# Eighteen rotating weight slots and a written-out expert program on TensorE in a hybrid decoder step

**Trace summary.** How to read it: one execution, slowest core, us unless ns; L and a number is a source line. 1 busy time by engine, 2 the same in 40 slices (tenths; PEclk the granted TensorE clock), 3 DMA queues, 4 the chain that set the end, 5 groups by cost and what they waited for, 6 DMA issues and landing times.

```text
span 1112.1 us, 13670 instructions
## 1 busy us (share of the span) xinstructions
PE 1075.6 (97%) x5237; PEld 443.4 (40%) x5237; DVE 349.0 (31%) x652; ACT 191.0 (17%) x310; POOL 15.0 (1%) x39
## 2 busy tenths in 40 slices
PE   6999999999999999999999999999999899999996
PEld 5758553333333333333333333333333233333332
DVE  5855331122222222222222222222221322222224
ACT  3453211111111111111011111111111011111112
POOL 3100000000000000000000000000000000000000
PEclk9999988999999999999999999999998899999999
DMA  9661736999999999999999999999999999999994
GB/s 311 242 186 47 265 151 284 424 426 426 426 428 427 427 425 426 427 425 427 425 427 427 425 423 426 427 427 426 427 428 425 425 425 426 426 427 426 426 423 176
DMA packets 54062, 425.30 MB, mean 382 GB/s; under 512 B 7391, under 2 KB 14166, under 8 KB 21274
## 3 DMA queue, kind: packets, MB, share of 16 engines
q1 hardware_dynamic: 53368, 424.67, 92.0%
q0 software_dynamic: 512, 0.26, 0.1%
q10 hardware_dynamic: 162, 0.09, 0.0%
HBM read 422.69 MB, written 2.35 MB: 382 GB/s over the span
## 4 chain that ended last, share of the span: by engine, by line
PE 67%; DMA 31%; DVE 1%; issue 1%; ACT 0%; SPq 0%; DVEq 0%
DMA raw<-in_w_gu 30%; PE ps L1384 29%; PE ps L1398 12%; PE ps L1108 6%; PE ps L1405 5%; PE ps L1364 4%; PE ps L1266 3%; PE ps L1427 2%; PE ps L1154 1%; PE ps L1371 1%; DMA wv<-in_w_in 1%; PE ps L1444 1%; PE ps L1420 1%; PE ps L1325 0%; PE ps L1290 0%
## 5 line engine op out<-in xcount | busy, mean ns | idle before, releaser
L1384 PE MATMUL ps<-raw,xT 128*64 128x512 f32 x2048 | 466.5, 601 | 17.9 <-DMA raw<-in_w_gu 14.2
L1384 PEld LDWEIGHTS ps<-raw,xT 128*64 128x64 f32 x2048 | 141.5, 138 | 311.4 <-issue 280.4
L1398 PE MATMUL ps<-raw,actT 128*64 128x512 f32 x992 | 218.3, 592 | 0.0
L1001 DVE TENSOR_TENSOR hS<-ps,bguT 128x512 f32<-128x512 f32 x64 | 41.2, 686 | 360.0 <-PE ps L1427 359.3
L1027 DVE TENSOR_TENSOR yacc<-ps,yacc 128x1024 f32<-128x1024 f32 x93 | 108.1, 1218 | 137.2 <-PE ps L1405 137.2
L1398 PEld LDWEIGHTS ps<-raw,actT 128*64 128x64 f32 x992 | 71.2, 137 | 141.2 <-issue 141.0
L616 ACT ACTIVATE xr<-ps 128x512 f32<-128x512 f32 x32 | 19.1, 597 | 403.0 <-PE ps L1364 401.4
L1405 PE MATMUL ps<-yS,GT 64*128 64x512 f32 x372 | 88.2, 606 | 0.0
L1364 PE MATMUL ps<-u,sel 128*64 128x512 f32 x372 | 85.1, 592 | 0.0
L988 DVE TENSOR_TENSOR sel<-slot_no,pos 128x192 f32<-128x192 f32 x32 | 11.5, 358 | 154.8 <-PE ps L1364 154.8
L1405 PEld LDWEIGHTS ps<-yS,GT 64*128 64x128 f32 x372 | 33.3, 186 | 54.4 <-issue 54.4
(11 more groups left out here) (307 smaller groups left out, 550.3 us busy)
## 6 DMA issues: line engine op xcount, KB each, us to landing
raw<-in_w_gu SPq DMA_DIRECT2D x128, 2048.0 KB, 21.0
raw<-in_w_down SPq DMA_DIRECT2D x128, 1024.0 KB, 22.5
wv<-in_w_in SPq DMA_DIRECT2D x3, 2048.0 KB, 13.7
raw<-in_w_in SPq DMA_DIRECT2D x2, 2048.0 KB, 21.6
wv<-in_w_out SPq DMA_DIRECT2D x1, 4096.0 KB, 14.0
wv<-in_state_gla SPq DMA_DIRECT2D x8, 128.0 KB, 2.4
wv<-v_rows SPq DMA_DIRECT2D x4, 256.0 KB, 5.3
out_gla_s<-wv SPq DMA_DIRECT2D x8, 128.0 KB
```

The lines of the kernel that those rows point to most:

```text
L1001: dve.tensor_tensor(hS[:, n, :].rearrange("p (k s) -> p k s", k=8), turned[:, n], bguT[:, 8 * n:8 * n + 8, bass.ds(e_of(i - 1), 1)].broadc ...
L1384: last = pe.matmul(ps[S * w:S * w + S, n, :], xT[:, k % 4, k // 4, :], raw[:, k, col:col + 512], start=(k == 0), stop=(k == KD - 1))
L1398: last = pe.matmul(ps[S * w:S * w + S, bank, :], acts[:, k, :], weights[:, col:col + 512], start=(k == 0), stop=(k == KD - 1))
```

**Starting point.**

| | before |
|---|---|
| median of 3 runs | 1112.66 us |
| profiled execution, its own time | 1113.86 us |
| its span | 1112.1 us |
| TensorE busy | 1075.6 us, 97% |
| DMA, mean over the span | 382 GB/s, 425.30 MB |
| chain that ended last | PE 67%, DMA 31% |
| instructions fetched (queues q8 and q14) | 0.28 MB |

**Computes.**

```python
h = h + jnp.concatenate([out_a, out_b], axis=-1) @ w_out
u2 = _rmsnorm(h, g_ffn)
h = h + _moe(u2.reshape(B * T, D), w_router, b_router, w_gu, b_gu, w_down, b_down).reshape(B, T, D)
...
def expert_block(args):
    tok, e = args
    xb = u_pad[tok]
    gu = xb @ w_gu[e] + b_gu[e]
    gate = jnp.minimum(gu[:, :D_FF], SWIGLU_LIMIT)
    lin = jnp.clip(gu[:, D_FF:], -SWIGLU_LIMIT, SWIGLU_LIMIT)
    act = (lin + 1.0) * gate * jax.nn.sigmoid(SWIGLU_ALPHA * gate)
    return act @ w_down[e] + b_down[e]
```

**Change tried.** The weight memory becomes one tensor, `mem`, of which the first eighteen megabytes are nine pairs of slots. The six new slots lie where the mixer has its projection weights (`wv`, which holds `wout` too), so they come free when the mixer's output projection is done. The expert-stage tensors are packed behind them. A piece has no place of its own any more: the places of an expert's pieces move on by six pairs of nine with every expert. SyncE's loads are written out for experts 2 to 23 (`ahead`), with waits that name the piece whose place is taken; from expert 24 on (`in_turn`) the waits are again those of before. Of the second expert, three gate and linear pieces (6 MB) are loaded ahead of the output projection's end, the fourth and half of the first expert's down weights (4 MB together) right after it, the other half (2 MB) when the first piece has been used. TensorE's passes are written out, one after the other, since each has other addresses; VectorE and ScalarE keep their loops. `g_final` is loaded before the last down weights and not after them, and the result is written in place in `yacc`.

```diff
+    NSLOT = 18
+    EXTRA = NV - NE + 1
...
-        raw = sb(ctx, "raw", [P, NPIECE, 2048])
+        mem = sb(ctx, "mem", [P, NPIECE * 2048 + 23792])
+        raw = mem[:, 0:NSLOT * 2048].rearrange("p (s n) -> p s n", n=2048)
+        pairs = mem[:, 0:NSLOT * 2048].rearrange("p (s n) -> p s n", n=4096)
...
+        wv = region(0, 3, KD, 512)
+        uT = region(12288, KD, NT)
...
+        hT = region(12288, KD, NT)
+        guS = region(12288, D)
...
-        gfin = raw[:, 8, 0:D]
-        yout = flat(raw[:, 9:11, :])[:, 0:TC * D].rearrange("p (c d) -> p c d", c=TC)
-        junk = raw[:, 4, 0:D]
+        bdn = gff[0:NE, :]
+        GTd = region(21984, 4 * TC * NE)[0:NE, 0:TC * P]
+
+        gfin = gff
+        junk = u2[:, 0, :]
...
+        def pair_of(e, p):
+
+            n = (e * 6 + 7 + p // 2) % (NSLOT // 2) if e > 0 else p // 2
+            return pairs[:, n, :]
+
+        def half_of(e, p):
+
+            n = (e * 6 + 8 + (p - 8) // 2) % (NSLOT // 2)
+            return pairs[:, n, 2048 * (p % 2):2048 * (p % 2) + 2048]
+
+        def end_half(p):
+
+            return pair_of(NE - 1, GU[(p - 8) // 2])[:, 2048 * (p % 2):2048 * (p % 2) + 2048]
...
-            def piece(p, i, first=False):
-
-                if not first:
+            def gate_linear(p, i, e):
+
+                src = A["w_gu"][0, bass.ds(e_of(i), 1), p * P:(p + 2) * P, :].rearrange("e (p k) n -> p (e k) n", p=P)
+                load(pair_of(e, p).rearrange("p (k n) -> p k n", k=2), src, f"piece_in{p}")
+
+            def down(p, i, e):
+
+                r = (p - 8) * 2 * P
+                src = A["w_down"][0, bass.ds(e_of(i), 1), r:r + 2 * P, :].rearrange("e (p k) n -> p (e k) n", p=P)
+                load(half_of(e, p).rearrange("p (k n) -> p k n", k=2), src, f"piece_in{p}")
+
+            def landed(p, n):
+
+                sp.wait_ge(sem(f"piece_in{p}"), 16 * n)
+
+            for p in GU[1:]:
+                gate_linear(p, 0, 0)
+            for p in GU[:3]:
+                landed(p, 1)
+                gate_linear(p, 1, 1)
+            landed(GU[3], 1)
+            sp.wait_ge(sem("out_done"), 5)
+            gate_linear(GU[3], 1, 1)
+            down(DN[0], 0, 0)
+            down(DN[1], 0, 0)
+            sp.wait_ge(sem("used0"), 1)
+            down(DN[2], 0, 0)
+            down(DN[3], 0, 0)
+            sp.wait_ge(sem("u2_ready"), 3)
+            load(bdn, A["b_down"][0], "bdn_in")
+
+            def ahead(e):
+
+                landed(GU[0], e)
+                sp.wait_ge(sem("used2" if e == 2 else "used6"), 1 if e == 2 else e - 1)
+                gate_linear(GU[0], e, e)
+                landed(GU[1], e)
+                sp.wait_ge(sem("used4" if e == 2 else "used9"), 1 if e == 2 else e - 2)
+                gate_linear(GU[1], e, e)
+                landed(GU[2], e)
+                sp.wait_ge(sem("used6" if e == 2 else "used11"), 1 if e == 2 else e - 2)
+                gate_linear(GU[2], e, e)
+                landed(GU[3], e)
+                sp.wait_ge(sem("used0"), e)
+                gate_linear(GU[3], e, e)
+                for p in DN:
+                    landed(p, e - 1)
+                    sp.wait_ge(sem("used2" if p < DN[2] else "used4"), e)
+                    down(p, e - 1, e - 1)
+
+            def in_turn(i, e):
+
+                for p in GU:
                     sp.wait_ge(sem(f"used{p}"), i)
-                e = e_of(i)
-                if p in GU:
-                    src = A["w_gu"][0, bass.ds(e, 1), p * P:(p + 2) * P, :].rearrange("e (p k) n -> p (e k) n", p=P)
-                    load(raw[:, p:p + 2, :], src, f"piece_in{p}")
-                else:
-                    r = (p - 8) * 2 * P
-                    src = A["w_down"][0, bass.ds(e, 1), r:r + 2 * P, :].rearrange("e (p k) n -> p (e k) n", p=P)
-                    load(raw[:, p, :].rearrange("p (k n) -> p k n", k=2), src, f"piece_in{p}")
-
-            for p in (*GU[1:], *DN):
-                piece(p, 0, first=True)
-            sp.wait_ge(sem("out_done"), 5)
-            load(bdn, A["b_down"][0], "bdn_in")
-            for p in GU:
-                piece(p, 1)
-            def round_of(i):
-                for p in GU:
-                    piece(p, i)
+                    gate_linear(p, i, e)
                 for p in DN:
-                    piece(p, i - 1)
-
-            with sp.Fori(2, SPLIT) as i:
-                round_of(i)
+                    sp.wait_ge(sem(f"used{p}"), i - 1)
+                    down(p, i - 1, e - 1)
+
+            for e in range(2, SPLIT):
+                ahead(e)
             sp.wait_ge(sem("flag_ready"), 1)
             over = sp.value_load(flag[0:1, 0:1], min_val=0, max_val=1)
...
+            for e in range(SPLIT, NE):
+                in_turn(more + e, e)
+            sp.wait_ge(sem("bd_done"), 2 * TC)
+            load(gfin, A["g_final"].rearrange("(a n) -> a n", a=1).broadcast_to([P, D]), "gfin_in")
             n = more + (NE - 1)
             for p in DN:
-                sp.wait_ge(sem(f"used{(p - 8) // 2 * 2}"), n + 1)
+                sp.wait_ge(sem("used0" if p < DN[2] else "used2"), n + 1)
                 r = (p - 8) * 2 * P
-                load(raw[:, p - 8, :].rearrange("p (k n) -> p k n", k=2),
-                     A["w_down"][0, NE - 1, r:r + 2 * P, :].rearrange("(p k) n -> p k n", p=P), "end_in_a" if p < DN[2] else "end_in_b")
-            sp.wait_ge(sem("used8"), n)
-            load(gfin, A["g_final"].rearrange("(a n) -> a n", a=1).broadcast_to([P, D]), "gfin_in")
+                load(end_half(p).rearrange("p (k n) -> p k n", k=2),
+                     A["w_down"][0, bass.ds(e_of(n), 1), r:r + 2 * P, :].rearrange("e (p k) n -> p (e k) n", p=P), "end_in_a" if p < DN[2] else "end_in_b")
             sp.wait_ge(sem("y_ready"), 1)
-            sp.dma_start(O["y_p"][0, 0:P - NM, :], yout[NM:P, 0, :]).then_inc(sem("out_y"), 16)
+            sp.dma_start(O["y_p"][0, 0:P - NM, :], yacc[NM:P, 0, :]).then_inc(sem("out_y"), 16)
...
-            def gu(i, k0, k1):
+            def gu(i, e, k0, k1):
 
                 for k in range(k0, k1):
                     if k % 2 == 0:
                         pe.wait_ge(sem(f"piece_in{k}"), 16 * i + 16)
+                        weights = pair_of(e, k)
                     for n in range(2):
                         for w in range(2):
-                            col = w * 1024 + n * 512
-                            last = pe.matmul(ps[S * w:S * w + S, n, :], xT[:, k % 4, k // 4, :], raw[:, k, col:col + 512], start=(k == 0), stop=(k == KD - 1))
+                            col = (k % 2) * 2048 + w * 1024 + n * 512
+                            last = pe.matmul(ps[S * w:S * w + S, n, :], xT[:, k % 4, k // 4, :], weights[:, col:col + 512], start=(k == 0), stop=(k == KD - 1))
                     if k % 2 == 1:
                         last.then_inc(sem(f"used{k - 1}"), 1)
 
-            def dn(i, p, acts, weights, bank, at_end=False):
-
-                if at_end:
+            def dn(i, e, p, acts, bank):
+
+                if e == NE:
                     pe.wait_ge(sem("end_in_a" if p < DN[2] else "end_in_b"), 32)
+                    weights = end_half(p)
                 else:
                     pe.wait_ge(sem(f"piece_in{p}"), 16 * (i - 1) + 16)
+                    weights = half_of(e - 1, p)
...
-            passes(pe, body, middle, finish)
+            for e in range(SPLIT):
+                body(e, e)
+            middle()
+            pe.wait_ge(sem("flag_ready"), 1)
+            over = pe.value_load(flag[0:1, 0:1], min_val=0, max_val=1)
+            with pe.If(over):
+                with pe.Fori(0, EXTRA // 3) as g:
+                    for f in range(3):
+                        body(g * 3 + (SPLIT + f), SPLIT + f)
+            more = over * EXTRA
+            for e in range(SPLIT, NE - 1):
+                body(more + e, e)
+            finish(more + (NE - 1), NE - 1)
```

More of the change, by code:

```diff
@@ L78, in hybrid_layer_kernel @@
         G_MIX, LAM, CONV_W, CONV_B, BRA, BRX, GNA, BGATE, GNB, G_FFN = 0, 8, 12, 28, 32, 36, 40, 44, 46, 47
[L81 to L106, removed]
@@ L107, in hybrid_layer_kernel, with region @@
-        me.close()
+        def region(first, *dims):
+            n = 1
+            for d in dims:
+                n *= d
+            got = mem[:, NPIECE * 2048 + first:NPIECE * 2048 + first + n]
+            if len(dims) == 2:
+                got = got.rearrange("p (a b) -> p a b", a=dims[0])
+            elif len(dims) == 3:
+                got = got.rearrange("p (a b c) -> p a b c", a=dims[0], b=dims[1])
+            return got
+        wv = region(0, 3, KD, 512)
+        uT = region(12288, KD, NT)
@@ new lines, in hybrid_layer_kernel @@
+        proj = region(14528, 20, NT)
+        spare = region(20128, 2, MA, NT)
+        low_rank = region(22368, KD * 32 + HB * DK)
+        wide = region(22880, NT + KD * 32)
+        seg = region(23416, NT)
+        cm = region(23696, CH)
+        fold = region(23760, 32)
+        hT = region(12288, KD, NT)
```

(72 more changed lines are left out.)

**Predicted.** Expert passes were taken as a near balance of the 426 GB/s weight stream and TensorE; 14.8 us from the filled gap less about 0.8 us gave 14 us, from 1112.7 to 1098.6 us, range 1095.5 to 1106 us.

**Effect.** Change in run time: -0.4%.

The changed kernel takes 1108.3 us (median of 5 runs, 1107.53 to 1109.13) where the kernel before takes 1112.66 us: a ratio of 0.996, 95% interval 0.9948 to 0.9971. It is faster by 4.4 us; 14.1 us were forecast. Its span is 1107.3 us.

The account below looks back on a forecast made before the run.

Parts of the forecast that it names:

- this gap: Weight stream between first expert's load and TensorE's first use: filled with 6.3 MB, an estimated 14.8 us at 426 GB/s.
- The 14.2 us of waits for weights: Expert passes: TensorE's 13 waits for gate and linear weights, 14.2 us in all, go as the stream's end moves ahead.
- After expert 23 nothing is lost: Passes after expert 23: waits on slots are the old ones, but TensorE is the late one there, so no loss.
- the sum: Whole kernel: 14.8 us less about 0.8 us, 14 us gained, from 1112.7 to 1098.6 us.
- The longer program: TensorE's instruction fetch: one long run, estimated half a megabyte more, about 1 us of the stream.
- The way to a slower kernel: Written-out passes: TensorE waits 1 us for instructions in each of 30, about 1128 us; chance of slower 0.06.
- The earlier load of g_final: End of the stream: costs the last weights another 1 us, partly taken by the slack of the end.

**Why the prediction was wrong: one stop at a branch, and a stream that the code held up.**

The main cause, in one place: the change gains 13.0 us up to the bias stage between expert 23 and 24, and the written-out program takes most of it back. 6.2 us are lost right there, 5.5 of them because TensorE stands still for 7.3 us behind its branch (1.8 us before) until, as we read it, the code behind it has been fetched. Another 1.4 us go at the end, in two waits for the last down weights. What is left is 4.8 us in the profiled executions, 4.4 us by the medians. Taking out the branch alone brings back only 1.3 us (1108.3 to 1107.0), since the second cost then shows: a stream that the fetched code holds up by more than was forecast.

1. *The weight stream stands still between the first expert's load and TensorE's first use, and the change fills this gap with 6.3 MB, 14.8 us.* Right. The stream moved 354 to 405 GB/s from 155 to 165 us, where the kernel before had at most 26. With 4 of the 6 MB held back until the first use, the kernel took 1117.7 us and TensorE reached the bias stage at 852.6 us, as before the change. Against the same written-out program on the old slots the change is 16.2 us earlier there (839.9 for 856.1 us), some 1.9 us of it by an earlier start.

2. *The 14.2 us of waits for weights go with it.* In part: they fell by 9.3 us, to 4.9. TensorE came to the bias stage 13.0 us earlier, but some 1.7 us of this are luck. In the changed kernel's profile the granted clock was 0.96 from 170 to 175 us, for 0.63 in the kernel before, and the first 48 products ended at 179.5 us for 181.3. A run with the same program up to the branch, whose clock rose late (0.62), came there 11.3 us earlier. What is missing is the stream that the code held up (item 4).

3. *After expert 23 nothing is lost, since TensorE is the late one there.* This step failed, and the sum had no term for the branch. Being the late one means that every stop of TensorE counts in full, and a new one had been put there. The branch that repeats experts is never taken into its body by these inputs, but the jump past it goes over three written-out passes. TensorE stood 7.3 us. With the branch taken out the stop was 0.04 us. With the branch over one pass it came in two parts: 1.6 us, one product, then 4.3 us. So neither the flag nor its registers cost the time, and a shorter jump alone does not help (1108.4 us). In all five runs with the stop, one instruction packet came some 2 to 3 us before TensorE went on; with the branch out a packet came at 854 to 855 us too, and TensorE ran on. The Trainium skill, "Runtime: NRT & Kernel Launch", section "Instruction fetch mechanics", says that a taken branch whose target lies outside the fetched window waits for a fetch. The trace agrees: one packet of 16 KB on the instruction queue inside the 7.3 us, and none from 850 to 865 us in the kernel before, whose stop was 1.8 us.

4. *The longer program costs about 1 us of the stream.* This term was mis-sized. It was worked out as if the packets were shared by all DMA engines (0.5 MB at 426 GB/s). With the program written out and the old slots kept, TensorE was 3.2 us later at the bias stage, and the whole kernel 9.1 us slower, 5.5 of them at the branch. With the branch gone and the deeper waits kept to the end, loops of three passes in place of the written-out program gave 4.1 us (1106.4 to 1102.3), with 19 packets for 41. Part of this is a ragged end: the program waits for whole pieces, and with the written-out program and the deeper waits the last 8 us of the stream ran on part of the DMA engines only, with loops 4 us. In the former run TensorE then waited 3.8 us, its granted clock fell to half, and its next 16 products took 6.4 us for 3.6. The changed kernel itself, with the old waits at the end, did not end ragged; its end lost the 1.4 us of waits, and with the deeper waits to the end these were gone. That the packets sit on the engines that finish late is a reading that fits these runs and is not shown; the trace has a mean over the 16 engines and not which of them lags.

5. *The way to a slower kernel: a wait for code in each of 30 passes.* It did not happen. The written-out passes ran at 28.2 us each, as the looped ones did, with no "issue" in between. The right worry was put in the wrong place: while the program runs straight on, the fetch does not stop TensorE, and where it jumps, it does.

6. *The earlier load of g_final costs about 1 us.* Not shown. Loaded behind the last down weights it gave 1.8 us and 2.4 us in two comparisons whose intervals overlap. In the first the last down weights landed no earlier; in the second TensorE was already 1.8 us ahead at the bias stage, before g_final is loaded in either.

Taking out the branch alone gave 1107.0 us, and keeping the deep reserve of slots to the end alone gave 1106.7 us; both together, 1106.4 us. The stops bound one after another: TensorE's stop hid the late end of the stream. With loops of three passes on top of both the time fell to 1102.3 us, and with the late g_final to 1099.9 us, of which the last step is not shown to be g_final's. That this is close to the 1098.6 us forecast is in part chance: TensorE still waited 2.7 us for the last down weights there. These kernels are also right only where no expert has to be repeated. So the forecast's gain is in the filled gap, and the code took most of it back.

**What to carry to other kernels.**

When a change writes out a program, look for the blocks that it still jumps over, and for which engine is the late one where they stand: there the stop is paid in full. A program fetched beside a saturated stream can cost more than its bytes: here 3.2 us up to the bias stage, where all 0.47 MB of added packets are an estimated 1.1 us at 426 GB/s. So write out only as many passes as it takes for the addresses to repeat (here three of 32). Before a gain of 1 or 2 us is given to an edit, compare where the runs stood ahead of it: here a clock that rose earlier or later moved the bias stage by 1.7 us with the same program. A gain of lead at the start reaches the end only if every later stage can keep it: check the last transfers and the last stop before adding it to the sum.

**What the runs showed of the hardware.**

- A loop of three passes ran without new instruction packets: none on the queue that carries TensorE's (q8) from 600 to 800 us, where the written-out program had 8. By those 8 packets of 16 KB in about 7 passes, three passes are an estimated 55 KB of code. So they stayed in place across the backward jumps, and TensorE shows no "issue" wait at these.
- A wait of TensorE's near the end cost more than its length: it stood for 3.8 us, its granted clock was 0.50 from 1080 to 1084 us (the lower of its two levels, 1.2 GHz), and the next 16 products took 6.4 us for 3.6. In the run with loops, where it waited at most 1.1 us at a time, the clock stayed at 1.00; in the fastest run it waited 2.7 us, the clock was 0.50 from 1076 to 1078 us, and the same 16 products took 5.4 us.
